# Softmax attentions of an even block: key-major scores with a running elementwise maximum in place of row maxima and probability transposes

## The chip, the cores and the metric

One core of a Trainium2 chip runs the whole program. The metric is the device time of one execution in microseconds (us). Three runs of the kernel before gave 3795.27, 3798.45 and 3806.0 us; the median is 3798.45 us.

## The reference, cut to what matters

The program is a stack of blocks over 1024 latent tokens and 256 context tokens: an even block (two attentions, A and B), an odd block (a convolution and attention D), a gated linear attention (GLA) and a feed-forward. Only the attentions A and B of the even block are touched. Both are grouped attentions, 8 query heads on 2 key heads, head size 64, in float32:

```
def gqa_attend(q, k, v, bias=None, sink=None):
    s = jnp.einsum("bqhgd,bkhd->bhgqk", q, k, preferred_element_type=jnp.float32) * ATTN_SCALE
    if bias is not None:
        s = s + bias
    if sink is not None:
        sink_col = jnp.broadcast_to(sink.astype(jnp.float32)[None, :, :, None, None], s.shape[:-1] + (1,))
        p = jax.nn.softmax(jnp.concatenate([s, sink_col], axis=-1), axis=-1)[..., :-1]
    else:
        p = jax.nn.softmax(s, axis=-1)
    return jnp.einsum("bhgqk,bkhd->bqhgd", p.astype(v.dtype), v)
```

In A every latent query sees all 1280 keys (1024 latent, 256 context). In B a block of 128 latent queries sees the 256 context keys and the keys of its own block and its two neighbours, within a band of 128 positions, and each head has a sink. The context queries see the 256 context keys. Each output is multiplied by silu of a gate, and the result goes into the out projection.

## The kernel before

Activations lie feature-major: partitions are features, columns are tokens. `QK` holds four query tiles (heads t and t+4 in the two halves of the partitions of tile t) and one key tile; `VE` holds V token-major, 128 tokens by 128 features for each of 10 token tiles; `G` holds the gates and takes the result. `even_half("evA")` projects A's tensors, `attention("A")` runs, then `even_half("evB")` and `attention("B")`, then the out projection `evO` and its residual. PE waits at the end of each attention until its last output is in `G` (`mixed`), so the two attentions are stages with nothing of their neighbours beside them.

An attention is a list of units, one for each block of 128 queries and head: 64 latent and 16 context units. A unit of A has these parts, with the line of the program for each:

- L668, PE: scores, queries stationary, the keys in chunks of up to 512 columns moving. The contraction has all 128 rows, since the keys of the other head's half are zero (`KZ`, two key copies, padded by GpSimd).
- L1298, DVE: the negated maximum of the 1280 scores of each query (in B L1313 adds the mask and takes the maximum in one pass, L1317 brings in the sink).
- L1007, ACT: exp with that maximum as bias; it also gives the row sum.
- L683, PE: ten 128x128 transposes of the probabilities into PSUM; L1274 on DVE and L1015 on ACT copy them back to SBUF.
- L696, PE: ten products, a transposed probability tile stationary, 64 columns of V moving.
- after 8 units: L1266 and L1267 divide by the sums, L718 transposes, L1282 multiplies into the gate.

`attention_plan` spreads the parts of a unit over steps, and each engine walks the same list of steps in its own order. Each engine executes its queue strictly in the order written; a wait on a semaphore holds all that stands behind it.

In hardware each float32 product is two passes (two weight loads, two streams of the moving columns), so the trace shows 2 records for each `matmul`. A transpose is one pass.

Of the kernel before, what the change touches and what calls it, by code (L numbers as in the profile page):

```python
# [120 lines left out]

def program(nc, wall, wdown, wglr, wgate2, vec, xl_in, xc_in, consts, ropes, bmask, dmask, rpb, out):
    with ExitStack() as ctx:
        def sb(name, shape):
            return ctx.enter_context(nc.sbuf_tensor(name, shape, F32))

        def sem(name):
            return ctx.enter_context(nc.semaphore(name))
# [11 lines left out]
        ST = sb("softmax_stats", [P, 2, 4, 8])  # L140
# [3 lines left out]
        ARENA = 41760  # L144
# [91 lines left out]
        keys_ready = sem("keys_of_each_half_ready")  # L236
# [73 lines left out]
        KZ = [QK[:, 4, :], area(39936, TOK)]  # L310

        def unit_a(qt, h, ctx_q):
            kz = KZ[h // 4]
            qcol = (LAT if ctx_q else 0) + qt * P
            u = {"h": h, "q": QK[:, h % 4, qcol:qcol + P]}
            vs = slice(64 * (h // 4), 64 * (h // 4) + 64)
            if ctx_q:
                u["chunks"] = [(0, kz[:, LAT:TOK], CTX)]
                u["v"] = [VE[:, QT + i, vs] for i in range(2)]
                u["span"] = (0, CTX)  # L320
            else:
                u["chunks"] = [(c, kz[:, c:c + n], n) for c, n in ((0, 512), (512, 512), (LAT, CTX))]
                u["v"] = [VE[:, i, vs] for i in range(TOK // P)]
                u["span"] = (0, TOK)
            u["mask"] = None
            u["nt"] = len(u["v"])
            u["gate"] = (qcol, qcol + P)
            return u

        BM = area(SCR + 4 * 640 + BANK, 1152)  # L330

        def unit_b(qt, h, ctx_q):
            u = unit_a(qt, h, ctx_q)
            if not ctx_q:
                kz = KZ[h // 4]
                vs = slice(64 * (h // 4), 64 * (h // 4) + 64)
                lo, hi = max(qt - 1, 0), min(qt + 2, QT)
                w = (hi - lo) * P
                u["chunks"] = [(BANK - w, kz[:, lo * P:hi * P], w),
                               (BANK, kz[:, LAT:TOK], CTX)]  # L340
                u["span"] = (BANK - w, BANK + CTX)
                u["v"] = [VE[:, i, vs] for i in list(range(lo, hi)) + [QT, QT + 1]]
                u["nt"] = len(u["v"])
                u["mask"] = BM[:, 640:1152] if qt == QT - 1 else BM[:, (128 if qt == 0 else 0):640]
            return u
# [4 lines left out]
        def unit_d(qt, h):  # L350
# [13 lines left out]

        att_units = {
            "A": [unit_a(q, h, False) for q in range(QT) for h in range(HEADS)]
            + [unit_a(q, h, True) for q in range(2) for h in range(HEADS)],
            "B": [unit_b(q, h, False) for q in range(QT) for h in range(HEADS)]
            + [unit_b(q, h, True) for q in range(2) for h in range(HEADS)],
            "D": [unit_d(q, h) for q in range(QT) for h in range(HEADS)],  # L370
        }
        att = {}
        for name, units in att_units.items():
            width = {"A": TOK, "B": 640, "D": D_LOCAL + CTX}[name]
            base = SCR if name != "D" else 14336
            at = {"units": units, "plan": attention_plan(units, HEADS),
                  "P": area(base, 2, width), "PT": area(base + 2 * width, 2, width),
                  "ON": area(base + 4 * width, BANK),
                  "gate": (lambda a, b: G[:, 0:4, a:b]) if name == "A" else
                          (lambda a, b: G[:, 4:8, a:b]) if name == "B" else  # L380
                          (lambda a, b: DG[:, :, a:b]),
                  "sink": name == "B"}

            at["tb"] = [6 * BANK] if name == "A" else [6 * BANK, 2 * BANK]
            at["t_free"] = [sem(f"att{name}_t_free{i}") for i in range(len(at["tb"]))]
            for s in ("scores", "maxed", "exped", "t_ready", "pv", "normed", "sink_in", "sink_out", "mixed"):
                at[s] = sem(f"att{name}_{s}")
            att[name] = at
# [51 lines left out]
        def _(sp):  # L440
# [13 lines left out]
            for g in range(NW):  # L454
                if g == MOD0:
                    sp.dma_start(ROPE, ropes).then_inc(rope_in, 16)
                if g == GBASE["evO"]:

                    sp.wait_ge(qk_done, 10)
                    sp.dma_start(BM, bmask).then_inc(bmask_in, 16)  # L460
                load_weight(g)
# [19 lines left out]
        def _(pool):  # L481
# [4 lines left out]

            pool.memset(KZ[1][0:64, :], 0.0).then_inc(pool_done, 1)
            for n in range(2):
                pool.wait_ge(qk_done, 5 * (n + 1))
                pool.tensor_copy(KZ[1][64:128, :], KZ[0][64:128, :]).then_inc(pool_done, 1)  # L490
                pool.wait_ge(pool_done, 2 * n + 2)
                pool.memset(KZ[0][64:128, :], 0.0).then_inc(pool_done, 1)
                pool.wait_ge(pool_done, 2 * n + 3)
                pool.nop().then_inc(keys_ready, 1)

            pool.wait_ge(att["B"]["mixed"], 10)
# [45 lines left out]
            pool.wait_ge(pool_done, 6)  # L542
# [7 lines left out]
        def _(pe):  # L550
# [171 lines left out]

            even_half("evA", True)
            pe.wait_ge(qk_done, 5)
            pe.wait_ge(keys_ready, 1)
            pe.wait_ge(v_ready, 10)
            attention("A", TINDEX[("evB", "qk", 0)])
            pe.wait_ge(att["A"]["exped"], len(att["A"]["units"]))
            pe.wait_ge(att["A"]["mixed"], 10)
            even_half("evB", False)  # L730
            pe.wait_ge(qk_done, 10)
            pe.wait_ge(keys_ready, 2)
            pe.wait_ge(v_ready, 20)
            attention("B", TINDEX[("evO", "res", 0)])
            pe.wait_ge(att["B"]["mixed"], 10)
# [170 lines left out]
        def _(act):  # L906
# [110 lines left out]

            even_half("evA", True)
            attention("A")
            even_half("evB", False)  # L1020
            attention("B")
# [112 lines left out]
        def _(dve):  # L1134
# [84 lines left out]
            def even_half(ph, first):  # L1219
# [17 lines left out]
                for i in range(TOK // P):  # L1237
                    t, o = ready(ph, "v", i)
                    if not first and i == 0:
                        dve.wait_ge(att["A"]["pv"], 80)  # L1240
# [82 lines left out]
            link(dve.tensor_scalar(NSINK[:, :], vcol("sink", 0, 8), -1.0, None, ALU.mult))  # L1323
            even_half("evA", True)
            attention("A")
            even_half("evB", False)
            dve.wait_ge(bmask_in, 16)
            attention("B")

            def residual(ph, gated, next_norm):  # L1330
                for m in range(KT):
                    t, o = ready(ph, "res", m)
                    if gated is None:
# [64 lines left out]
            dve.wait_ge(pool_done, 7)  # L1398
# [150 lines left out]
```

## Time and profile before

| | |
|---|---|
| median of 3 runs | 3798.45 us (3795.27 to 3806.0) |
| span of the profiled execution | 3802.8 us |
| PE busy | 3571.5 us, 94% of the span |
| DVE, ACT, GpSimd busy | 1217.7, 693.9, 132.7 us |
| attention A, from its first score to the next projection | 266.32 to 661.06: 394.7 us |
| attention B, likewise | 862.5 to 1062.37: 199.9 us |
| mean granted TensorE clock | 0.944 of 2.4 GHz |

The page gives a span for the profiled execution and no other time for it; the span is 4.35 us above the median of the runs. In the page "PE" is the matmul stream, "PEld" the weight load that overlaps it, and "PEclk" the clock that was granted, as a share of 2.4 GHz. A chain of waits is the work that ended last, followed back. The stages are told apart by the lines of their instructions.

### The profile page before, as it was taken

The numbers are of one execution on the slowest core, as the hardware profiler recorded it, in microseconds if no ns is written. First come the engines' busy times: TensorE is split into PE (matmuls) and PEld (weight loads), VectorE is DVE, ScalarE is ACT, GpSimd is POOL, SyncE is SP. The second block draws the span as 40 slices with busy tenths as digits, with TensorE's granted clock in tenths as the row PEclk, the third lists the DMA queues.
The fourth block names the chain that finished last, engine by engine and source line by source line (L and its number), as shares of the span: only waits on it lengthen the run. The fifth ranks groups of instructions, "written<-read, shape, count | busy, mean of one in ns | idle before, by whom it ended". The sixth has DMA issues, their size and how long they took to land.

```text
span 3802.8 us, 30250 instructions
## 1 busy us (share of the span) xinstructions
PE 3571.5 (94%) x12890; PEld 2018.7 (53%) x12890; DVE 1217.7 (32%) x1582; ACT 693.9 (18%) x1109; POOL 132.7 (3%) x143
## 2 busy tenths in 40 slices
PE   7899999999999899999999598999798999999997
PEld 4557777568866444446884233446343444444443
DVE  3724444206611329514661511002513222221002
ACT  3114443004400200014440122010101111110000
POOL 0000000000000000006320000000000000000000
PEclk9999999999988899999999799985699999999998
DMA  6000000010012110104111001100010111110011
GB/s 215 23 28 1 1 1 1 28 62 18 1 56 77 55 33 34 33 28 104 39 32 33 18 17 44 39 28 1 6 39 28 39 39 39 39 54 31 31 46 44
DMA packets 37477, 141.02 MB, mean 37 GB/s; under 512 B 4864, under 2 KB 5120, under 8 KB 35680
## 3 DMA queue, kind: packets, MB, share of 16 engines
q1 hardware_dynamic: 31104, 121.61, 9.7%
q0 software_dynamic: 6240, 17.47, 1.9%
q8 instruction: 103, 1.69, 0.2%
q14 instruction: 30, 0.25, 0.0%
HBM read 134.87 MB, written 6.82 MB: 37 GB/s over the span
## 4 chain that ended last, share of the span: by engine, by line
PE 92%; DVE 5%; ACT 1%; DMA 1%; issue 0%; SPq 0%; POOL 0%; DVEq 0%; ACTq 0%; POOLq 0%
PE ps L567 49%; PE ps L668 8%; PE ps L899 8%; PE ps L696 8%; PE ps L683 4%; PE ps L825 3%; PE ps L853 2%; PE ps L753 2%; DVE arena L1154 2%; PE ps L620 2%; PE ps L864 2%; DMA arena<-in_wall 1%; PE ps L643 1%; PE ps L602 1%; PE ps L583 1%
## 5 line engine op out<-in xcount | busy, mean ns | idle before, releaser
L567 PE MATMUL ps<-arena 128*128 128x512 f32 (+1 forms) x4512 | 1884.8, 581 | 54.3 <-DVE arena L1178 20.9
L567 PEld LDWEIGHTS ps<-arena 128*128 128x128 f32 x4512 | 873.9, 194 | 1062.0 <-issue 1032.1
L696 PEld LDWEIGHTS ps<-arena 128*128 128x128 f32 x2912 | 359.5, 192 | 14.8 <-issue 3.7
L696 PE MATMUL ps<-arena 128*128 128x64 f32 x2912 | 359.0, 270 | 2.6 <-DVE arena L1267 2.3
L899 PE MATMUL ps<-arena 128*128 128x512 f32 x704 | 302.3, 592 | 0.0
L668 PE MATMUL ps<-arena 128*128 128x512 f32 (+2 forms) x704 | 282.8, 485 | 5.9 <-ACT arena L1007 3.8
L683 PEld LDWEIGHTS ps<-consts,arena 128*128 128x128 f32 x1456 | 178.3, 144 | 138.4 <-issue 76.2
L683 PE MATMUL ps<-consts,arena 128*128 128x128 f32 x1456 | 239.5, 276 | 3.2 <-DVE arena L1274 2.0
L899 PEld LDWEIGHTS ps<-arena 128*128 128x128 f32 x704 | 133.8, 190 | 168.4 <-issue 168.4
L1274 DVE COPY arena<-ps 128x512 f32<-128x512 f32 (+1 forms) x224 | 146.2, 653 | 240.2 <-PE ps L683 239.7
L1444 DVE SCALAR_TENSOR_TENSOR arena<-ps,vectors,arena 128x1023 f32<-128x1023 f32 x44 | 56.4, 1283 | 461.3 <-ACT arena L1124 461.3
L1037 ACT ACTIVATE arena<-ps 128x1024 f32<-128x1024 f32 (+2 forms) x58 | 49.1, 846 | 586.0 <-PE ps L567 442.8
L1372 DVE SCALAR_TENSOR_TENSOR x_ctx<-arena,vectors,x_ctx 128x1024 f32<-128x1024 f32 x120 | 154.2, 1285 | 4.3
L1015 ACT ACTIVATE arena<-ps 128x512 f32<-128x512 f32 (+2 forms) x240 | 107.2, 447 | 258.5 <-PE ps L683 258.5
L1124 ACT ACTIVATE arena<-ps,vectors 128x1024 f32<-128x1024 f32 x44 | 53.0, 1204 | 541.6 <-PE ps L567 541.6
L1007 ACT ACTIVATE arena<-arena,softmax_stats 128x896 f32<-128x896 f32 (+2 forms) x128 | 118.1, 923 | 166.1 <-DVE softmax_stats L1311 91.8
L936 ACT ACTIVATE arena<-x_lat 128x1024 f32<-128x1024 f32 x48 | 50.5, 1052 | 525.0 <-DVEq L1342 509.4
L668 PE MATMUL ps<-arena,x_ctx 128*128 128x512 f32 (+2 forms) x384 | 132.6, 430 | 9.1 <-ACT arena L1007 7.4
L1298 DVE TENSOR_REDUCE softmax_stats<-ps 128x1 f32<-128x1280 f32 (+1 forms) x80 | 102.1, 1276 | 120.9 <-PE ps L668 120.5
L1334 DVE TENSOR_TENSOR x_lat<-ps,x_lat 128x1024 f32<-128x1024 f32 x16 | 19.6, 1225 | 365.8 <-PE ps L899 281.8
L825 PE MATMUL ps<-arena 128*128 128x512 f32 x256 | 113.8, 605 | 5.8 <-DMA arena<-in_wall 5.8
L1154 DVE RECIPROCAL arena<-arena 128x1024 f32<-128x1024 f32 (+1 forms) x15 | 109.5, 7300 | 19.2 <-ACT arena L940 19.2
(150 smaller groups left out, 2141.0 us busy)
## 6 DMA issues: line engine op xcount, KB each, us to landing
arena<-in_wall SPq DMA_DIRECT2D x188, 512.0 KB, 3.5
arena<-expanded_bias POOLq DMA_DIRECT2D x80, 160.0 KB, 3.9
arena<-in_wdown SPq DMA_DIRECT2D x8, 1408.0 KB, 6.1
x_lat<-in_xl_in SPq DMA_DIRECT2D x4, 1024.0 KB, 10.1
out<-x_lat SPq DMA_DIRECT2D x8, 512.0 KB, 3.0
expanded_bias<-in_rpb POOLq DMA_DIRECT2D x1, 2560.0 KB, 18.6
x_ctx<-in_dmask POOLq DMA_DIRECT2D x5, 320.0 KB, 3.5
x_ctx<-in_xc_in SPq DMA_DIRECT2D x4, 256.0 KB, 11.3
```

What stands on the lines that cost most here:

```text
L567: mm = pe.matmul(ps[:, o + c:o + c + n], W[:, g % WSLOTS, k, :], rhs(k, c, n), start=(k == 0), stop=(k == KT - 1))
L668: mm = pe.matmul(ps[:, o + c:o + c + n], u["q"], k, start=True, stop=True)
L683: mm = pe.transpose(ps[:, tb + x * P:tb + (x + 1) * P], at["P"][:, u % 2, (j + x) * P:(j + x + 1) * P], IDENT)
L696: mm = pe.matmul(ps[:, OB + u["h"] * 64:OB + u["h"] * 64 + 64], at["PT"][:, v % 2, j * P:(j + 1) * P], u["v"][j], start=(j == 0), stop=(j ...
L825: mm = pe.matmul(ps[:, o:o + 512], HG[:, k, i * P:(i + 1) * P], W[:, :, k, :], start=(k == 0), stop=(k == KT - 1))
L899: mm = pe.matmul(ps[:, o + c:o + c + n], WD[m % 2][:, k, :], ACTV[:, k, c:c + n], start=(k == 0), stop=(k == DOWN_K - 1))
L1007: act.activation(at["P"][:, u % 2, 0:c1 - c0], src, ACT.Exp, bias=ST[:, g % 2, 1, h:h + 1], accum_out=ST[:, g % 2, 2, h:h + 1]).then_inc(a ...
L1015: act.activation(at["PT"][:, u % 2, j * P:(j + n) * P], ps[:, tbank(at, tg):tbank(at, tg) + n * P], ACT.Copy)\
L1154: link(dve.reciprocal(rs, rs))
L1274: dve.tensor_copy(at["PT"][:, u % 2, j * P:(j + n) * P], ps[:, tbank(at, tg):tbank(at, tg) + n * P])\
L1298: dve.tensor_reduce(nm, ps[:, o + c0:o + c1], AX_X, ALU.max, negate=True).then_inc(at["maxed"], 1)
L1372: link(dve.scalar_tensor_tensor(acc, U[:, j, k:k + LAT], V[:, w + k:w + k + 1], acc, ALU.mult, ALU.add))
```

## The change

Attentions A and B are written anew as `soft_attention`; attention D keeps the old code. Scores are made key-major once: 128 keys on the partitions, and 8 heads times 128 queries as 1024 columns. An item is one block of queries with one tile of 128 keys: A has 84 items in 10 groups (8 groups of 10, 2 of 2), B has 42 items (6 groups of 5, 2 of 4, 2 of 2). For an item:

- PE (L805): two products of 64 contraction rows and 512 columns, one in each half of the array's rows, for the heads of the two key heads. Nothing is padded, so `KZ` and GpSimd's copies and memsets go.
- ACT (L1156): copy of the 1024 columns from PSUM into a ring of SBUF buffers (14 in A, made of the residual `XL` and free space, 9 in B). For the masked items of B (14 of 42) DVE adds the mask instead.
- DVE (L1500): elementwise maximum of this item and the running `KEY_MAX`, both in SBUF, for all but a group's first item.
- after a group's last maximum: PE (L781) transposes the 8 tiles of `KEY_MAX`, in two halves through one PSUM bank, DVE (L1513) reduces each half to negated maxima, PE (L792) spreads them with 8 transposes over all partitions in PSUM.
- DVE (L1507): adds the spread negated maximum (PSUM) to the item (SBUF), in place.
- ACT (L1165): exp in place.
- GpSimd (L536): running sum `PROB_SUM` of the items, both operands in SBUF.
- PE (L823): four products with V stationary (64 columns, two in each half of the array's columns) and 256 probability columns moving.
- once for each group: PE (L834) 8 products for the denominators, DVE reciprocal, PE (L844) 8 products that spread it, ACT (L1148) copy of the output, DVE (L1537, L1541) two multiplications into the gate.

`XL` and `XC` are overwritten by the rings and by `KEY_MAX` and `PROB_SUM`, so they are loaded again: 2 MB after A, 3 MB after B. The order is that of `group_plan`. In a step, `F` makes an item (score, copy, maximum) and `B` handles an item of the group before (shift, exp), with `PV` two steps later.

```
+def group_plan(sizes):
+    items = [(g, j) for g, n in enumerate(sizes) for j in range(n)]
+    first = [sum(sizes[:g]) for g in range(len(sizes) + 1)]
...
+    for n, (g, j) in enumerate(items):
+        steps[n]["F"] = n
+        at = max(at + 1, first[g + 1] - 1 + 2)
+        steps[at]["B"] = n
+        steps[at + 2]["PV"] = n
+        if j == 0:
+            steps[first[g + 1]]["MT"] = g
+            steps[at]["NB"] = g
+        if j == sizes[g] - 1:
+            steps[at + 3]["OE"] = g
+            steps[at + 3]["DEN"] = g
+            steps[at + 4]["MIX"] = g
```

The queue of ACT (the rows are the copy and the exp; `OE` stands ahead of the copy):

```
+                    if "F" in st and not at["is_masked"][st["F"]]:
+                        n = st["F"]
+                        act.wait_ge(at["st"], n + 1)
...
+                        act.activation(ring[n % len(ring)], ps[:, o:o + 2 * BANK], ACT.Copy).then_inc(at["filled"], 1)
...
+                    if "B" in st:
+                        n = st["B"]
+                        act.wait_ge(at["shifted"], n + 1)
+                        p = ring[n % len(ring)]
+                        act.activation(p, p, ACT.Exp).then_inc(at["exped"], 1)
```

The queue of DVE:

```
+                        if j:
+                            dve.wait_ge(*in_ring(at, n))
...
+                            dve.tensor_tensor(KEY_MAX, one, p, ALU.max).then_inc(at["maxed"], 1)
+                    if "B" in st:
+                        n = st["B"]
+                        g, j = items[n]
+                        if j == 0:
+                            dve.wait_ge(at["bcast"], g + 1)
+                        p = ring[n % len(ring)]
+                        dve.tensor_tensor(p, ps[:, NM_BC:NM_BC + 1024], p, ALU.add).then_inc(at["shifted"], 1)
```

GpSimd's sums, and the products with V:

```
+                    pool.wait_ge(at["exped"], n + 1)
...
+                    pool.tensor_tensor(PROB_SUM, one, ring[n % len(ring)], ALU.add).then_inc(at["pooled"], 1)
...
+                        for kv in range(2):
+                            for half in range(2):
+                                r = slice(64 * half, 64 * half + 64)
+                                o = PV_O + 256 * kv
...
+                                mm = pe.matmul(ps[r, o:o + 256], VE[:, kt, 64 * kv:64 * kv + 64], heads,
```

The reloads stand in the queue of SP:

```
+                if g == GBASE["evB"] + WSLOTS:
+                    sp.wait_ge(soft["A"]["mixed"], 10)
+                    sp.dma_start(XL[:, 0:4, :], xl_in[:, 0:4, :]).then_inc(x_back[0], 16)
...
+                if g == GBASE["evO"] + WSLOTS:
+                    sp.wait_ge(soft["B"]["mixed"], 10)
+                    sp.dma_start(XCv, xc_in).then_inc(x_back[1], 16)
+                    sp.dma_start(XL[:, 4:8, :], xl_in[:, 4:8, :]).then_inc(x_back[1], 16)
```

ACT's queue at the start of attention A, before (exp L1007 of a unit waits for its maximum, L1015 copies transposed probabilities):

```order
L1007 ACTIVATE arena,softmax_stats<-ps,softmax_stats 128x1280 [waits attA_maxed] x2
L1015 ACTIVATE arena<-ps 128x512 [waits attA_t_ready]
L1015 ACTIVATE arena<-ps 128x256 [waits attA_t_ready]
L1007 ACTIVATE arena,softmax_stats<-ps,softmax_stats 128x1280 [waits attA_t_ready,attA_maxed]
L1015 ACTIVATE arena<-ps 128x512 [waits attA_t_ready]
```

And now (L1156 is the copy of scores, L1165 the exp; `attA_shifted` is given by DVE's L1507, `attA_st` by PE's scores):

```order
L1156 ACTIVATE x_lat<-ps 128x1024 [waits attA_st] x8
L1156 ACTIVATE arena<-ps 128x1024 [waits attA_st] x4
L1165 ACT_TABLE_LOAD
L1165 ACTIVATE x_lat<-x_lat 128x1024 [waits attA_shifted]
L1156 ACTIVATE arena<-ps 128x1024 [waits attA_st]
L1165 ACTIVATE x_lat<-x_lat 128x1024 [waits attA_shifted]
L1156 ACTIVATE arena<-ps 128x1024 [waits attA_st]
```

The copies of the first group stand alone at the front; from there on each exp stands ahead of the next copy.

DVE's queue at the same place, before (L1298 the maximum of a unit, L1274 a copy of transposed probabilities):

```order
L1298 TENSOR_REDUCE softmax_stats<-ps 128x1 [waits attA_scores] x2
L1274 COPY arena<-ps 128x512 [waits attA_t_ready]
L1298 TENSOR_REDUCE softmax_stats<-ps 128x1 [waits attA_scores]
L1274 COPY arena<-ps 128x512 [waits attA_t_ready]
L1298 TENSOR_REDUCE softmax_stats<-ps 128x1 [waits attA_scores]
```

And now, around the first group's end (L1500 the maximum, L1507 the shift; `attA_filled` is given by ACT's copy, `attA_bcast` by PE's L792):

```order
L1513 TENSOR_REDUCE softmax_stats<-ps 128x4 [waits attA_max_t] x2
L1520 ISA [waits attA_reduced]
L1500 TENSOR_TENSOR x_ctx<-arena 128x1024 [waits attA_max_t,attA_filled]
L1507 TENSOR_TENSOR x_lat<-ps,x_lat 128x1024 [waits attA_bcast]
L1500 TENSOR_TENSOR x_ctx<-x_ctx,arena 128x1024 [waits attA_maxed,attA_filled]
L1507 TENSOR_TENSOR x_lat<-ps,x_lat 128x1024
```

Each maximum, which waits for ACT's copy of the same step, stands ahead of the shift, for which ACT's exp of the same step waits.

## Rows read from the trace of the kernel before

**Rows 1.** The page's parts 1 and 2: engines, and the span in 40 slices
```profile
PE 3571.5 (94%) x12890; PEld 2018.7 (53%) x12890; DVE 1217.7 (32%) x1582; ACT 693.9 (18%) x1109; POOL 132.7 (3%) x143
...
PEclk9999999999988899999999799985699999999998
```

**Rows 2.** Stages: PE, PEld, DVE, ACT, POOL busy, granted clock, DMA share, GB/s
```profile
266.32:661.06 394.74, 383.93 (x2472) 292.70 (x2473) 167.58 (x190) 157.68 (x289) 0.00 (x0) 1.00 0.01 2
862.50:1062.37 199.87, 192.50 (x1337) 165.43 (x1336) 134.84 (x355) 80.00 (x218) 0.00 (x0) 1.00 0.02 6
```

**Rows 3.** Chain of waits in A, 480 to 486 us: start, us, engine, line
```profile
480.22 1.06 PE ps L696 x10
481.28 0.91 PE ps L668 x2
482.20 0.44 PE ps L683 x4
482.63 0.86 PE ps L668 x2
483.49 0.58 PE ps L683 x4
484.07 0.43 PE ps L668 x2
484.51 1.06 PE ps L696 x10
```

**Rows 4.** Groups by line and form: DVE, ACT and GpSimd operations nearest to the new ones
```profile
L1164 DVE TENSOR_TENSOR arena<-arena 128x1024 f32<-128x1024 f32 x28 | 34.3, 1225 | 2.8
L1334 DVE TENSOR_TENSOR x_lat<-ps,x_lat 128x1024 f32<-128x1024 f32 x16 | 19.6, 1225 | 365.8 <-PE ps L899 281.8 <-PE ps L567 84.0
L1037 ACT ACTIVATE arena<-ps 128x1024 f32<-128x1024 f32 x28 | 28.7, 1024 | 368.6 <-PE ps L567 368.6
L1082 ACT ACTIVATE arena<-arena 128x1024 f32<-128x1024 f32 x4 | 4.2, 1057 | 0.0
L1274 DVE COPY arena<-ps 128x512 f32<-128x512 f32 x192 | 132.7, 691 | 226.9 <-PE ps L683 226.9
L531 POOL TENSOR_TENSOR arena<-arena,x_ctx 128x640 f32<-128x640 f32 x40 | 60.9, 1552 | 6.6 <-DMA arena<-expanded_bias 6.6
L490 POOL COPY arena<-arena 64x1280 f32<-64x1280 f32 x2 | 2.5, 1250 | 694.7 <-DVE arena L1217 694.7
```

**Rows 5.** Same view: DVE's masked maxima, in D (L1306) and in B (L1313)
```profile
L1306 DVE CUSTOM_DVE_ANT_0 arena<-ps,arena 128x640 f32<-128x640 f32 x64 | 52.8, 825 | 25.2 <-PE ps L668 16.0 <-POOL arena L531 7.9 <-DVE arena L1282 1.3
L1313 DVE CUSTOM_DVE_ANT_0 arena<-ps,arena 128x640 f32<-128x640 f32 x48 | 39.6, 825 | 0.9 <-DVE arena L1282 0.9
```

**Rows 6.** Chain of waits, hand-overs between DVE and ACT
```profile
159.42 1.50 DVE arena L1150
160.92 0.03 issue
160.95 0.02 DVEq L1152
160.98 0.02 issue
161.00 1.28 ACT arena L940
162.28 0.03 issue
162.31 8.16 DVE arena L1154
```

**Rows 7.** Chain of waits at the start of GLA: transposes, then 64-row products
```profile
2537.91 1.08 PE ps L838 x8
...
2540.18 1.81 PE ps L838 x8
...
2543.29 2.04 PE ps L853 x6
2545.33 1.04 PE ps L864 x4
2546.38 1.15 PE ps L853 x2
```

**Rows 8.** Stages of and around GLA, columns as in Rows 2
```profile
2533.00:2543.00 10.00, 5.09 (x33) 3.94 (x31) 0.00 (x0) 5.09 (x5) 0.00 (x0) 0.87 0.16 52
2543.00:2680.00 137.00, 136.71 (x377) 89.09 (x377) 30.06 (x63) 7.63 (x15) 0.00 (x0) 0.50 0.00 0
2680.00:2720.00 40.00, 20.27 (x33) 7.78 (x32) 26.90 (x14) 10.59 (x11) 0.00 (x0) 0.67 0.00 0
2720.00:2760.00 40.00, 33.39 (x64) 13.92 (x65) 25.64 (x13) 5.18 (x5) 0.00 (x0) 0.81 0.05 14
```

**Rows 9.** Chain of waits: the out projection after B, with two-column products (L620)
```profile
859.00 3.47 PE ps L620 x32
1062.37 19.14 PE ps L567 x48
```

**Rows 10.** The page's part 6: KB for each, median us from issue to landing
```profile
x_lat<-in_xl_in SPq DMA_DIRECT2D x4, 1024.0 KB, 10.1
```

More of the change, by code:

```diff
@@ L119, in attention_plan @@
     return steps
+def group_plan(sizes):
+    items = [(g, j) for g, n in enumerate(sizes) for j in range(n)]
+    first = [sum(sizes[:g]) for g in range(len(sizes) + 1)]
+    steps = [dict() for _ in range(len(items) + 24)]
+    at = -1
+    for n, (g, j) in enumerate(items):
[10 more added lines that the diff above has]
+            steps[at + 4]["MIX"] = g
+    while not steps[-1]:
+        steps.pop()
+    return items, first, steps
 def program(nc, wall, wdown, wglr, wgate2, vec, xl_in, xc_in, consts, ropes, bmask, dmask, rpb, out):
@@ L330, in program @@
[L330 to L345, printed above, removed]
+        MASK_PREV, MASK_NEXT = area(SCR + 6656, P), area(SCR + 6656 + P, P)
@@ new lines, in program, with group_a @@
+        RING_A = [XL[:, k, :] for k in range(KT)] + [area(SCR + 1024 * i, 1024) for i in range(6)]
+        RING_B = [XL[:, k, :] for k in range(4, KT)] + [area(SCR + 1024 * i, 1024) for i in range(5)]
+        KEY_MAX, PROB_SUM = XC[:, 0:1024], XC[:, 1024:2048]
+        O_EVAC = area(SCR + 6144, BANK)
+        def group_a(qt, ctx_q):
+            c0 = (LAT if ctx_q else 0) + qt * P
+            return {"q": (c0, c0 + P), "keys": [(i, None) for i in ((QT, QT + 1) if ctx_q else range(QT + 2))]}
@@ L363, in unit_d @@
             return u
[L365 to L371, printed above, removed]
+        S_T, NM_BC, PV_O, MISC = 0, 4 * BANK, 6 * BANK, 7 * BANK
@@ new lines, in program @@
+        lat_ctx = [(q, False) for q in range(QT)] + [(q, True) for q in range(2)]
+        soft = {}
+        for name, groups, ring, g_rows in (("A", [group_a(*x) for x in lat_ctx], RING_A, 0),
+                                           ("B", [group_b(*x) for x in lat_ctx], RING_B, 4)):
+            items, first, plan = group_plan([len(gr["keys"]) for gr in groups])
+            at = {"groups": groups, "items": items, "first": first, "plan": plan, "ring": ring, "g_rows": g_rows,
+                  "sink": name == "B"}
+            for x in ("st", "filled", "masked", "maxed", "max_t", "reduced", "neg_max", "bcast", "shifted", "exped", "pooled",
+                      "pv", "o_out", "den", "recip", "r_bcast", "scaled", "mixed", "sink_in", "sink_out"):
+                at[x] = sem(f"att{name}_{x}")
+            at["is_masked"] = [groups[g]["keys"][j][1] is not None for g, j in items]
+            at["max_before"] = [first[g] - g for g in range(len(groups) + 1)]
+            at["misc"] = []
+            for st in plan:
+                at["misc"] += [("MT", st["MT"], 0), ("MT", st["MT"], 1)] if "MT" in st else []
+                at["misc"] += [("DEN", st["DEN"], 0)] if "DEN" in st else []
+                at["misc"] += [("MIX", st["MIX"], 0)] if "MIX" in st else []
+            soft[name] = at
@@ new lines, in in_ring, with pooled_upto, misc_free @@
+        def in_ring(at, n):
+            k = sum(at["is_masked"][:n + 1])
+            return (at["masked"], k) if at["is_masked"][n] else (at["filled"], n + 1 - k)
+        def pooled_upto(at, n):
+            g, j = at["items"][n]
+            return at["max_before"][g] + max(j, 1)
+        def misc_free(at, use):
+            i = at["misc"].index(use)
+            if i == 0:
+                return None
+            kind, g, h = at["misc"][i - 1]
+            return (at["reduced"], 2 * g + h + 1) if kind == "MT" else (at["recip" if kind == "DEN" else "scaled"], g + 1)
```

248 lines of the change are left out of this document (193 added, 55 removed).

## The prediction, made before the change was run

> **What bounds the kernel now.** I read the page's shares first: PE is busy 94% of the span, DVE 32%, ACT 18%, GpSimd 3% [rows 1]. Then the two stages that the change touches. A takes 394.7 us with PE busy for 383.9, B 199.9 us with 192.5; the granted clock is 1.00, the upper of its two levels, in both [rows 2]. The chain of waits inside A names PE alone: one unit is 1.06 us of products with V, 0.91 + 0.86 + 0.43 of scores, 0.44 + 0.58 + some 0.23 of transposes, and a little more where pieces overlap, some 6.1 us for one head and one block of queries [rows 3]. So A and B are PE-bound, and DVE and ACT are idle for half of the time and more.
>
> **What PE gains.** A pass of 512 columns takes 0.43 us [rows 3], a product two passes, 0.87 us. An item needs 2 score products and 4 products of 256 columns. If the two halves of the array run at the same time, that is 0.87 + 0.87 = 1.75 us; if not, 3.5. Three 64-row products of 256 columns took 2.04 us at half clock [rows 7, 8]; one after another their six passes would be 6 x 0.43 = 2.6, in pairs 4 x 0.43 = 1.7 plus a start. So row halves do overlap. For column halves no row exists: 0.87 to 1.74, and I take 0.87 by the row for row halves. A group adds 8 + 8 transposes, 1.08 us for each eight [rows 7], 16 passes of two columns at 0.108 [rows 9] and 16 of 128 columns at about the same: 5.6 us. A group of 10 items costs PE 23 us, where 8 units cost 49 before. On PE alone A would be halved.
>
> **What takes PE's place.** The orders of ACT and DVE decide. In a step of A, ACT does copy(n), then exp(b); DVE does maximum(n), then shift(b). Maximum(n) needs copy(n); exp(b) needs shift(b); and copy(n+1) stands behind exp(b) in ACT's queue. So the four run one after the other, round and round, though they are on two engines: copy, maximum, shift, exp, copy. Their lengths: copy 1.024, exp 1.057, maximum 1.225 (two SBUF operands), shift 1.225 (one from PSUM) [rows 4]. The sum is 4.53 us; hand-overs cost 0.02 to 0.03 [rows 6]. I take 4.55 us for a step. PE's 1.75 us hide in it.
>
> **A, summed.** The first group is filled without exps: 0.9 + 2 x 1.0 + 9 maxima x 1.225 = 14 us. Its maximum is finished by 4 transposes 0.58, a reduction of 512 columns (0.69, as the copy of that size [rows 4]), both again, and the spreading 1.08: 4 us. The plan then has 73 steps with a copy and an exp: 73 x 4.55 = 332. At the seven later group borders the first item has no maximum (saves 1.2), but the next scores queue on PE behind the spreading, which waits for the reductions: from a group's last maximum to the end of the second exp after it I get 11.0 us against 11.4 in plain steps. The output copies on ACT (0.6 for each group) give that back, and I count both as nothing. At the end 11 items have only shift, exp and sum: 9 sums of GpSimd at 2.4 us = 22, then denominators, spreading and two multiplications, 5. Sum: 14 + 4 + 332 + 27 = 377 us, 18 less than before.
>
> **B, summed.** A middle group has 5 items. First, masked: mask 1.2, shift 1.2, two reductions and transposes 2.6, sink 0.3, spreading 1.1, next scores 0.9, less what overlaps: 6.7. Second: copy, maximum, shift 3.5. Third, masked: mask, maximum, shift on DVE 3.7, the exp beside it. Fourth and fifth: 4.5 each. With hand-overs, output copy and gates 24.2; six of them 145. The two groups of 4 take 30 together (the first is the fill), the two of context queries 21, the end 17. Sum 213 us, 13 more than before: short groups pay the border, which A pays once in ten items.
>
> **Edits with one answer.** `KZ`'s copies go: they were off the path; nothing. The reloads: 2 MB after A has 70 us of projection before the next weight behind it in SP's queue is needed; nothing. After B 3 MB must land before the first residual, 19.1 us later [rows 9]; 1 MB took 10.1 us beside three others [rows 10], so some 15 us: hidden, or 2 us at worst. By these sums alone the change is worth -5 us.
>
> **GpSimd beside DVE.** The sums are new: 640 elements took 1.55 us, 1024 scale to 2.48; with the 384 more at a plain copy's rate (0.98 ns an element) 1.93 [rows 4]. I take 2.4. A sum starts when an exp ends, and the next maximum is due one copy, 0.97 us, later. Both read two operands from SBUF. No row shows such a pair: DVE's masked maximum took 0.825 us in D, where GpSimd's adds ran part of the time, and 0.825 in B, where they did not [rows 5], but it takes one operand from SBUF. So the cost lies between nothing and a maximum that waits for the whole rest of the sum, 2.4 - 0.97 = 1.45 us. In A 56 maxima meet a sum: 0 to 81 us. In B the third item of a group meets it with 2.3 and two others with 1.45, 5.2 a group, 39 in all. I take the upper end; since the nearest row only clears one-operand work, this is a choice, and the largest in the sum: +120.
>
> By the Trainium skill, "SBUF — State Buffer", "Who interferes with whom", a DVE instruction with two SBUF inputs contends with a GpSimd instruction that reads SBUF, and the one that starts first blocks the other for its whole length. By that rule the upper end holds; without it the sum would be 120 us lower. No run so far shows it.
>
> **The clock.** With a step of 4.55 to 6 us PE is busy 40 to 50% of A at the upper clock. At the start of GLA PE alternated 1.08 us of transposes with 1.03 us of ACT: the mean clock of those 10 us is 0.87, the last eight transposes took 1.81 us, and it stayed at 0.50 (1.2 GHz) for the next 137 us though PE was busy throughout; where PE was 51% and 83% busy afterwards it was 0.67 and 0.81 [rows 7, 8]. So I expect the lower level in most of A and part of B. That costs at borders, where transposes, spreading and the next scores are on the chain: 2.6 us for each of 18 groups, 47 us; in B PE's own work at half clock (5 x 4.0 + 11.2 = 31) also passes the chain's 29. Between 0 and 60 us; I take 45.
>
> A pair of 64-row passes between full-array ones takes 1.15 us at half clock, where the streams need 2 x 0.43 [rows 7]. For that 0.3 I count twice 0.3 a step at half clock; it is in the 4.0. The Trainium skill, "TensorEngine Tiling (Array Packing)", "Key Properties", says that a change of tiling mode drains the engine, which speaks against alternating scores and products with V; the trace agrees in kind. Without it PE's step at half clock would be 3.5, and the sum would be the same to 5 us.
>
> **Sum.** 3802.8 - 5 + 120 + 45 = 3963 for the profiled execution; that lies 4.35 us above the median of the runs: 3958, rounded to 3960 us, A near 485 and B near 275.
>
> **Rivals.** (1) Contention is nothing and the clock stays up: 3802.8 - 5 - 4 = 3793 us, no change; for it speaks the masked maximum, unmoved beside GpSimd [rows 5], against it every stretch with PE busy for half of the time, none of which kept the upper clock [rows 8]. It decides at the maximum: if it stays 1.23 us beside sums, this or the next holds. Chance 0.12. (2) Contention nothing, clock low: PE needs 10 x 4.0 + 11 = 52 us a group in A at half clock against 48 of the chain, 31 against 27 in B; +47 and up to 65, against which a busy PE may win its clock back: 3880. Chance 0.14. (3) Column halves do not overlap and the clock is low: PE's step is 5.8, a group of A 69 us against 60, one of B 40 against 29: 3960 + 70 + 70 = 4100. Chance 0.08. (4) Faster: the round of four is not closed, because ACT's copy gets ahead of the exp or the two engines slide against each other. It decides by whether copy(n+1) starts before exp(b) ends. Then DVE is the bound: a group of A is 9 maxima, 10 shifts, 2 reductions and 2 multiplications, 26 us, A is 261 and B about 180: 3645. The queues as written speak against it; I may have read them wrongly. Chance 0.08. (5) My forecast, contention with a clock between its levels, 3915 (clock up) to 3990: 0.58.
>
> **How the numbers follow.** A measurement of this kernel can tell about 0.3%, 11 us. The range 3785 to 4060 leaves out rival 4, most of rival 3 and part of rival 1 below it: 0.2. Faster: rival 4 and a third of rival 1, 0.12. Same: 0.05. Slower: 0.83.
>
> **What would show it.** Right: in A ACT's exps wait for DVE's L1507 and DVE's maxima for ACT's L1156 or last 2.5 us and more, PE busy below 60% at the upper clock, a period of about 6 us. The chain of waits in A runs DVE and ACT in turn. Wrong: maxima of 1.23 us that start at the end of the copy (no contention), steps of 2.5 us (no round), PE in the chain for most of A (rival 3), or GpSimd's sums much off 2.4 us.

## The result and the profile after

The changed kernel takes 3975.47 us (median of 4 runs, 3972.27 to 3977.02), the kernel before 3797.88 us (median of 4). The ratio is 1.0465, with a 95% interval of 1.0451 to 1.048: it is 4.65% slower. The forecast was 3960 us.

The page of the changed kernel, parts 1 and 2, to be set beside [rows 1]:

```profile
PE 3507.8 (88%) x11554; PEld 1830.1 (46%) x11554; DVE 1341.3 (34%) x1414; ACT 706.8 (18%) x871; POOL 376.9 (9%) x244
...
PEclk9996666899777889999999979996599999999998
```

PE lost 64 us of work and DVE gained 124, GpSimd 244. The granted clock fell in slices 4 to 7 (A) and 11 to 13 (B). The same two stages as in [rows 2], by the same rule (first score to the next projection); columns as there:

```profile
264.37:748.40 484.03, 322.80 (x1489) 158.43 (x1489) 272.57 (x208) 173.17 (x179) 174.25 (x74) 0.70 0.00 1
945.88:1224.34 278.46, 192.20 (x985) 110.82 (x984) 153.48 (x169) 79.03 (x91) 75.77 (x32) 0.75 0.01 4
```

A went from 394.7 to 484.0 us (+89.3), B from 199.9 to 278.5 (+78.6). Together that is +167.9, and the span grew from 3802.8 to 3970.5, +167.7. So nothing was won or lost outside the two attentions: the reloads of `XL` and `XC` and the projections are where they were.

Where [rows 3] had PE alone, the chain of waits in A now has DVE and ACT in turn (start, us, engine, line; L1500 is the maximum, L1507 the shift, L1165 the exp, L1156 the copy):

```profile
380.43 1.01 ACT x_lat L1156
381.44 0.02 issue
381.46 2.56 DVE x_ctx L1500
384.03 1.15 DVE x_lat L1507
385.18 0.02 issue
385.20 0.04 ACT x_lat L1165
385.24 0.92 issue
386.16 1.01 ACT x_lat L1156
```

One step is 386.16 - 380.43 = 5.73 us: copy 1.01, maximum 2.56, shift 1.15, exp 0.96 and the hand-overs. It is the round of four, with a maximum that lasts 2.56 us instead of 1.225 [rows 4]. The timeline of the same step (start, us, engine, line, form, idle time before it) shows what stands beside it:

```profile
380.60 2.35 POOL L536 TENSOR_TENSOR x_ctx<-x_ctx,x_lat 128x1024 f32<-128x1024 f32 x1 [3.38 <-ACT x_lat L1165]
381.46 2.56 DVE L1500 TENSOR_TENSOR x_ctx<-x_ctx,x_lat 128x1024 f32<-128x1024 f32 x1 [2.03 <-ACT x_lat L1156]
```

GpSimd's sum ends at 382.95, the maximum at 384.02. DVE needs 1.07 us from the end of the sum.

### The profile page after: what moved, and what is told of

It is laid out like the page before. It is cut to its first block, busy times and chain, and to the rows that moved or that the text cites. A ratio compares the mean times of both kernels' runs of the same rounds, so it can differ in the third digit from the quotient of the medians.

```text
span 3970.5 us, 27274 instructions
## 1 busy us (share of the span) xinstructions
PE 3507.8 (88%) x11554; PEld 1830.1 (46%) x11554; DVE 1341.3 (34%) x1414; ACT 706.8 (18%) x871; POOL 376.9 (9%) x244
## 4 chain that ended last, share of the span: by engine, by line
PE 80%; DVE 12%; ACT 3%; issue 3%; POOL 1%; DMA 1%; SPq 0%; DVEq 0%; ACTq 0%; POOLq 0%
PE ps L611 47%; PE ps L1021 8%; DVE x_ctx L1500 4%; PE ps L947 3%; PE ps L712 2%; PE ps L740 2%; PE ps L975 2%; PE ps L664 2%; PE ps L875 2%; DVE arena L1303 2%; PE ps L986 2%; PE ps L834 1%; PE ps L823 1%; DVE x_lat L1507 1%; PE ps L727 1%
## 5 line engine op out<-in xcount | busy, mean ns | idle before, releaser
L611 PEld LDWEIGHTS ps<-arena 128*128 128x128 f32 x4512 | 872.5, 194 | 1061.7 <-issue 1029.2
L1021 PEld LDWEIGHTS ps<-arena 128*128 128x128 f32 x704 | 133.8, 190 | 168.4 <-issue 168.4
L805 PE MATMUL ps<-arena 64*128 64x512 f32 x504 | 181.8, 812 | 3.0 <-ACT arena L1101 1.4
L823 PE MATMUL ps<-x_lat,arena 128*64 128x256 f32 x544 | 98.3, 499 | 77.7 <-ACT x_lat L1165 47.4
L823 PE MATMUL ps<-arena 128*64 128x256 f32 x464 | 88.6, 519 | 53.2 <-ACT arena L1148 31.8
L536 POOL TENSOR_TENSOR x_ctx<-x_ctx,x_lat 128x1024 f32<-128x1024 f32 x48 | 113.1, 2357 | 105.7 <-ACT x_lat L1165 103.4
L1500 DVE TENSOR_TENSOR x_ctx<-x_ctx,x_lat 128x1024 f32<-128x1024 f32 x48 | 94.3, 1964 | 83.3 <-ACT x_lat L1156 82.4
L823 PEld LDWEIGHTS ps<-x_lat,arena 128*64 128x64 f32 x544 | 42.8, 171 | 150.0 <-ACT x_lat L1165 108.2
L740 PEld LDWEIGHTS ps<-arena 128*128 128x128 f32 x896 | 110.3, 192 | 3.1
L740 PE MATMUL ps<-arena 128*128 128x64 f32 x896 | 107.6, 271 | 0.0
L1165 ACT ACTIVATE x_lat<-x_lat 128x1024 f32<-128x1024 f32 x68 | 71.8, 1056 | 184.2 <-DVE x_lat L1507 183.8
```

Of the source, the lines that this page charges most:

```text
L536: pool.tensor_tensor(PROB_SUM, one, ring[n % len(ring)], ALU.add).then_inc(at["pooled"], 1)
L611: mm = pe.matmul(ps[:, o + c:o + c + n], W[:, g % WSLOTS, k, :], rhs(k, c, n), start=(k == 0), stop=(k == KT - 1))
L740: mm = pe.matmul(ps[:, OB + u["h"] * 64:OB + u["h"] * 64 + 64], at["PT"][:, v % 2, j * P:(j + 1) * P], u["v"][j], start=(j == 0), stop=(j ...
L805: mm = pe.matmul(ps[:, o:o + BANK], QK[r, 4, kt * P:(kt + 1) * P], QK[r, 0:4, c0:c1], start=True, stop=True)
L823: mm = pe.matmul(ps[r, o:o + 256], VE[:, kt, 64 * kv:64 * kv + 64], heads, start=(j == 0 and kv == 0), stop=(j == len(groups[g]["keys"]) - 1),
L1021: mm = pe.matmul(ps[:, o + c:o + c + n], WD[m % 2][:, k, :], ACTV[:, k, c:c + n], start=(k == 0), stop=(k == DOWN_K - 1))
```

## Experiments

All on the program as a whole; e1 to e6 are single executions, the others medians (the kernel before ranged from 3793.7 to 3807.5 us over all its executions, so a few us of a total say nothing). "Group" is the time from one spreading (L792) to the next in the middle of A, where a group has 10 items; "step" is a plain step there (in e7 and e8 that of half of a group; later steps there take 2.94, the pace of PE).

| | total us | A | B | group | step |
|---|---|---|---|---|---|
| before | 3797.9 | 394.7 | 199.9 | | |
| changed kernel | 3975.5 | 484.0 | 278.5 | 57.8 | 5.74 |
| e1: GpSimd's sum 8 columns wide | 3879.2 | 420.2 | 254.8 | 49.8 | 4.40 |
| e2: shift ahead of the maximum | 3791.3 | 362.5 | 223.7 | 41.0 | 3.31 |
| e3: both | 3697.9 | 289.4 | 203.1 | 31.1 | 2.27 |
| e4: scores issued three times | 3995.2 | 496.1 | 285.4 | 57.8 | 5.73 |
| e5: sum 512 columns wide | 3905.1 | 430.8 | 261.4 | 50.8 | 4.67 |
| e6: one of 8 denominator products | 3911.3 | 454.7 | 252.4 | 54.5 | 5.74 |
| e7: denominators on PE, shift first | 3745.3 | 313.8 | 221.9 | 33.7 | 2.27 |
| e8: A as in e7, B as before | 3723.8 | 313.5 | 200.2 | 33.7 | 2.27 |

### Is it GpSimd? e1 and e5

```diff
-pool.tensor_tensor(PROB_SUM, one, ring[n % len(ring)], ALU.add)
+pool.tensor_tensor(PROB_SUM[:, 0:8], one[:, 0:8], ring[n % len(ring)][:, 0:8], ALU.add)
```

> The changed kernel, with GpSimd's running sum L536 done on 8 of its 1024 columns (the denominators are wrong by that). Base: 3975 us, A 484.0, B 278.5, a step 5.74 us with maxima of 2.57. Theory (a maximum with two SBUF operands waits until the sum on GpSimd is over, and the four operations copy, maximum, shift, exp still run in turn): maxima all at 1.23 us, step 4.4 us; A 484 - 56 x 1.34 - some 15 at its end = 390 to 395, B 230 to 240, total about 3840. Rival (the maxima are long for another reason, such as ACT writing the ring beside them): maxima stay at 2.4 to 2.6, total 3970. Rival (no round of four): step falls to 2.5, A 260, total about 3700.

Measured: 3879.2 us, 96 less. The maxima of the kernel with the narrow sum (source rows: duration ns minimum, median, maximum):

```profile
L1500 DVE TENSOR_TENSOR x_ctx<-x_ctx,x_lat x48: 1224/1225/1226, 268.0 to 1071.8; 128x1024 f32<-128x1024 f32 x48
```

And of the changed kernel:

```profile
L1500 DVE TENSOR_TENSOR x_ctx<-x_ctx,x_lat x48: 1224/2404/2637, 268.8 to 1155.6; 128x1024 f32<-128x1024 f32 x48
```

Without the wide sums no maximum lasts longer than 1.227 us, so the stretch is GpSimd's doing. But the total stayed 39 us above what I expected: the sums cost 96 us, not 120 (88 in the two stages), and A and B without them are 420 and 255 us, not 390 to 395 and 230 to 240. Something else costs more than I had summed.

e5 asks how the loss goes with the sum's length. Only columns 0 to 511 are added.

> The changed kernel, GpSimd's running sum on 512 of its 1024 columns (the denominators are wrong by that). A sum of 512 should take 1.25 us (2.35 for 1024, 0.20 for 8). Theory (a maximum makes next to no progress while the sum runs, and 1.08 us after its end it is done): the sum ends 1.35 us after the exp, the maximum starts at 0.95 and ends at 2.4, so it lasts 1.45 to 1.5 us and a step 4.65 us; total 3885 to 3900, close to the kernel without sums (3879). Rival (the two share the reads, each slowed by the same factor while both run): the maximum of 2.57 beside 1.5 us of shared time has lost 1.34; with 0.4 us shared it loses 0.35, 1.58 us, step 4.75; the two differ in whether the maximum's end follows the sum's end by 1.08 us.

Measured: 3905.1 us, 5 above the expected range, and a step of 4.67, as expected. Timeline of one step:

```profile
412.07 1.29 POOL L536 TENSOR_TENSOR x_ctx<-x_ctx,arena 128x512 f32<-128x512 f32 x1 [3.39 <-ACT arena L1165]
412.94 1.50 DVE L1500 TENSOR_TENSOR x_ctx<-x_ctx,arena 128x1024 f32<-128x1024 f32 x1 [2.03 <-ACT arena L1156]
```

The rest of the sum at the maximum's start is 0.42 us here and 1.49 us with the full sum; the loss is 0.28 and 1.34. Both are the rest less some 0.15. The maximum ends 1.08 us after the sum's end in both. The changed kernel says the same over a range of rests: its 51 stretched maxima start 1.32 to 1.55 us before the end of a sum, and all end 1.08 to 1.09 us after it; none that overlaps a sum keeps its 1.225 us. So the maximum waits for the sum to end, with a first 0.15 us of its own that needs no waiting; the rival, two instructions that slow each other while both run, expected 1.58 us and a step of 4.75. The Trainium skill, "SBUF — State Buffer", "Who interferes with whom", calls the port pair that DVE shares with GpSimd an exclusive lock: the one that issues first has it for its whole instruction and the other is fully blocked. The traces agree to 0.15 us.

### Is it the order in DVE's queue? e2, e3 and e9

```diff
+if "B" in st:                     # shift, moved ahead of "F"
+    ...
+    dve.tensor_tensor(p, ps[:, NM_BC:NM_BC + 1024], p, ALU.add).then_inc(at["shifted"], 1)
 if "F" in st:
...
     dve.tensor_tensor(KEY_MAX, one, p, ALU.max).then_inc(at["maxed"], 1)
-if "B" in st:
-    ...
```

> The changed kernel, DVE's shift put ahead of the mask and maximum of the same step; same work, same result. Theory (round of four, contention with GpSimd): the round is opened, and what is left is that a maximum and a sum exclude each other: 1.23 + 2.35 = 3.6 us for a step. A 14 + 4 + 73 x 3.6 + 40 = 320 to 340, B about 230, total about 3780. Rival (contention alone makes the step, the order is innocent): A stays at 484, total 3975. Rival (with the round open PE at half clock is the bound, 10 x 4.0 + 11 = 52 us a group): A 440 to 450, total about 3920.

Measured: 3791.3 us, 184 less than the changed kernel. The shift needs nothing of the step's copy, so when it stands first, ACT's exp and DVE's maximum run side by side and the round of four is open. In the timeline of this kernel L1482 is the shift and L1507 the maximum:

```profile
345.77 8.98 POOL L536 TENSOR_TENSOR x_ctx<-x_ctx,x_lat 128x1024 f32<-128x1024 f32 x3 [2.85 <-ACT x_lat L1165]
346.79 2.43 DVE L1507 TENSOR_TENSOR x_ctx<-x_ctx,arena 128x1024 f32<-128x1024 f32 x1
...
349.14 1.21 DVE L1482 TENSOR_TENSOR x_lat<-ps,x_lat 128x1024 f32<-128x1024 f32 x1
350.28 2.25 DVE L1507 TENSOR_TENSOR x_ctx<-x_ctx,arena 128x1024 f32<-128x1024 f32 x1
```

In the plain steps GpSimd is now never idle, and a step is one sum and the blocking part of one maximum: 2.35 + 0.96 = 3.31. The sums are stretched too, to 3.15 us. The shift, with one operand from PSUM and one from SBUF, keeps its 1.21 us in the middle of GpSimd's work. A is 362.5 us and not the 320 to 340 expected. And not all of the 184 us is the round: the granted clock in A rises from 0.70 to 0.83, and 17 of the 20 groups' denominators (L834) take 1.9 to 2.4 us where 15 of 20 took 3.5 before, 1.6 us less for each on the path (see e6).

e3 joins both edits.

> Both edits: shift ahead of the maximum, and GpSimd's sum on 8 of 1024 columns (denominators wrong by that). Theory: DVE is the bound with 2.45 us for a step and 26 to 28 us for a group of ten; A about 260, B about 185, total about 3650; TensorE, 23 us of work in 28, mostly at its upper clock level. Rival (PE at half clock bounds): 52 us a group, A about 440, B about 250, total about 3900. If each edit alone gives what it should and both together no more than one, there is a third bound.

Measured: 3697.9 us, 48 more than expected, but 278 less than the changed kernel: 96 + 184 = 280, so the two losses add up, as far as single executions can say. A step is 2.27 us, DVE's own shift and maximum (1.06 + 1.21). A is 289 and not 260, as a group has 8.4 us beyond its ten steps.

e9 times e2.

> The kernel of e2_swap again, timed: DVE's shift of a step ahead of its maximum, nothing else changed against the changed kernel. One look gave 3791.3 us beside 3800.8 us for the kernel before. Expected 3785 to 3795 us, a ratio of 0.9965 to 0.9985 to the kernel before: the order of two instructions in DVE's queue is worth more than the whole loss of the change, and the change as it then stands is hardly worth anything. Rival: that look was a lucky one, and the ratio's interval takes in 1.

Measured: 3793.5 us (median of 10), ratio to the kernel before 0.9992, interval 0.9977 to 1.0006. The time is in the expected range, the ratio is not, and the interval takes in 1, as the rival said. With this order the new attention is worth no more than the old one: A gains 32 us, B loses 24.

### Is it the clock? e4

```diff
-for half in range(2):
+for half in (0, 1) * (3 if j >= 2 else 1):
```

> The changed kernel, the score products of every item but a group's first two issued three times (same values written again, so the result is the same): 3.5 us more PE streaming at half clock, 1.7 at full, in a step of 5.7. Theory (the lower clock level costs time only at group borders, where transposes, products with V, spreading and scores stand in the chain at 0.5): the mean granted clock of A rises from 0.70 to 0.9 and more, the border shrinks by some 4 us of 9, A 484 - 7 x 4 = 455, B 278.5 - 8 x 3 = 255 or, as PE's own work is near the bound in B, no change; total 3925 to 3955. Rival (the clock costs nothing): 3975. Rival (PE is already near the bound): slower, 4000 and more.

Measured: 3995.2 us, 20 more than the changed kernel, so my expectation fell; the last rival (PE near the bound, 4000 and more) is the nearest. The granted clock did rise, in A from 0.70 to 0.84:

```profile
266.40:762.49 496.09, 392.92 (x2000) 196.37 (x2001) 261.54 (x208) 174.19 (x179) 174.28 (x74) 0.84 0.00 2
```

But the plain steps stayed at 5.73 us, since PE is not in their chain, and the group at 57.8. The higher mean didn't reach the whole border: eight of A's ten denominators still took 3.5 us, as before. The first group, where PE sets the pace of the fill, became 10 us longer. So e4 shows that the clock is free in plain steps, and not what it costs at a border. A part of that is read from the changed kernel itself, whose borders come at either level. There a group whose opening spreading took 1.09 us lasts 56.95 us (three of the six), and one where it took 1.97 us 58.7: 1.8 us for the opening of a group. This isn't the whole price, since the denominators behind it ran at the lower level in both kinds.

### What is it at the borders? e6

Ten plain steps without contention are 44.0 us, but the group of e1 takes 48.65 us where its opening spreading runs at the upper clock. I had counted a border as nothing. The chain of waits of the changed kernel, after a border (L1148 is the output copy, L823 products with V, L834 the denominators, L536 the sum):

```profile
405.71 0.59 ACT arena L1148
406.30 0.14 issue
406.43 1.98 PE ps L823 x8
408.41 3.52 PE ps L834 x16
411.93 0.02 issue
411.95 0.02 POOLq L531
411.97 0.09 issue
412.06 2.35 POOL x_ctx L536
414.41 0.02 issue
414.43 0.04 ACTq L1154
414.47 0.04 issue
414.52 1.03 ACT x_lat L1156
```

`PROB_SUM` is a single buffer. GpSimd's first sum of a group waits until PE has read the last group's sum for the denominators (in the rows of L536, idle time of its engine in us and how often), and ACT's copy needs a ring buffer that this first sum frees:

```profile
  PE ps L834: 242.1, 17
```

So a border has a path ACT, PE, GpSimd, ACT of some 9 us that I had taken as hidden. e6 issues one denominator product in place of eight.

> The changed kernel, with PE's denominators L834 for 1 of 8 heads: 2 passes in place of 16 (the other heads divide by what is in PSUM, so the result is wrong). L834 took 3.5 us at the lower clock level in every group. Theory (after each border the chain runs through PE: output copy, products with V, denominators, and GpSimd, which may start the next group's sums only behind them, and whose sums free the ring): a group's period falls by 3.1 us from 57.8, A 484 to 462, B 278.5 to 255 or so; total about 3930. Rival (the denominators are hidden in steps of 5.7 us): 3975.

Measured: 3911.3 us, 64 less; A -29, B -26 (the rest lies outside the two stages, where nothing was changed). Groups that open at the upper clock take 54.0 us instead of 56.95, 3.0 less, which is just what L834 gave up (3.52 to 0.53). It is on the path in nearly all of the 20 borders: the chain of waits of the changed kernel passes through L834 at 18 of them, and so does that of e1, where the sums are narrow. How long it takes is a matter of the clock: 3.5 us for 15 of the 20 in the changed kernel, 1.9 at the upper level.

The same path explains a second thing. The late start of GpSimd after each border means that the first maxima of a group meet no sum: around the border above they start at 397.96, 402.36 and 407.24, and the first sum at 412.06. In A 43 of 74 maxima are longer than 1.4 us, in B 8 of 32.

### A version that gains: e7 and e8

Both losses come from the sum on GpSimd and from the order. e7 has the shift first; no work on GpSimd; the denominators as products of a stationary block of ones, which puts them on the same 64 rows as the outputs, so that no spreading of reciprocals is needed; one ACT copy for outputs and denominators; the transposes of the maximum in the banks of its spreading; and the groups of two context tiles first. The edits were not tried one by one.

```diff
-            prob_sums(soft["A"])
-            prob_sums(soft["B"])
...
+mm = pe.matmul(ps[r, o:o + 256], ONES[:, 0:64], heads,
+               start=(j == 0 and kv == 0), stop=(j == len(groups[g]["keys"]) - 1), ...)
...
-act.activation(O_EVAC, ps[:, PV_O:PV_O + BANK], ACT.Copy).then_inc(at["o_out"], 1)
+act.activation(OD_EVAC, ps[:, PV_O:PV_O + 2 * BANK], ACT.Copy).then_inc(at["o_out"], 1)
...
+dve.reciprocal(D_EVAC, D_EVAC).then_inc(at["recip"], 1)
```

> A kernel with the round opened and GpSimd taken out: shift ahead of the maximum, no running sum; PE makes the denominators with the products with V (ones of 128 x 64 stationary, the same 256 columns moving, 4 products more for an item), sinks are added by 8 small products, ACT copies both banks, DVE takes the reciprocal of 512 columns for a group (3.3 us); the maximum is transposed into the banks of the spread maxima, and the groups run from short to long. Right result. Theory (round and contention were the causes): DVE is the bound, 29.4 us of work for a group of ten, period 32 to 33; A 290 to 310, B 185 to 200, total 3680 to 3710, faster than the kernel before (3798). Rival (PE at its lower clock level bounds, 3 x 1.75 + 0.6 = 5.8 us an item): A 480 and more, total above 3950.

Measured: 3745.3 us, ratio to the kernel before 0.9846 (0.983 to 0.9862). It beats both kernels, but by less than expected: A is 313.8 (290 to 310 expected) and B 221.9 (185 to 200). Its stages:

```profile
267.37:581.12 313.75, 274.91 (x1841) 139.62 (x1841) 243.20 (x208) 177.71 (x179) 0.00 (x0) 0.96 0.01 2
778.47:1000.41 221.94, 169.39 (x1162) 95.60 (x1161) 166.62 (x159) 83.28 (x91) 0.00 (x0) 0.89 0.02 5
```

And its chain of waits at a border (L763 scores, L781 products with V, L789 denominators, L742 transposes of the maximum, L1459 maximum, L1478 reciprocal):

```profile
412.34 1.06 PE ps L742 x8
413.40 1.01 PE ps L781 x8
414.42 0.86 PE ps L789 x8
...
417.36 1.01 PE ps L781 x8
418.37 0.86 PE ps L789 x8
419.23 1.08 PE ps L763 x4
...
427.50 1.23 DVE x_ctx L1459
428.72 3.27 DVE x_ctx L1478
```

An item costs PE 1.08 + 1.01 + 0.86 = 2.95 us, more than DVE's step of 2.27, so PE falls behind within a group and catches up at the border. Ten items and 2.1 us of transposes are 31.6 of the 33.7 us of a group: A is near PE's bound again. B has the same borders with half of the items, and a reciprocal of 3.35 us in each: 20 of them in the program are 67 us of DVE.

So B may be better left as it was.

> Attention A as in e7_pe_denominators (shift first, denominators on TensorE, groups short to long), attention B put back to the units of the kernel before (zero-padded keys, two passes of scores per head, transposed probabilities). e7's windows are 313.8 us for A (before 394.7) and 221.9 us for B (before 199.9). If B's loss in e7 is the cost of its short groups, as its period says, then A stays 314 and B goes back to 200, and the time is 3745 - 22 = 3723 us (3715 to 3732). Rival: B's 22 us in e7 came from the clock or the work around it (the reload of the residual, the projection ahead of it), not from its groups: then B stays above 210 and the time is 3735 us or more.

Measured: 3723.84 us, ratio to the kernel before 0.9808 (0.979 to 0.9825). The expectation of 3723 held, and both stages came back as added up:

```profile
267.40:580.91 313.51, 275.74 (x1831) 140.21 (x1829) 243.29 (x208) 176.03 (x178) 0.00 (x0) 0.95 0.00 1
775.07:975.23 200.16, 192.79 (x1338) 165.68 (x1337) 134.78 (x355) 79.91 (x218) 0.00 (x0) 1.00 0.06 22
```

## Why the prediction was right, point by point

The time, the two stages (485 and 275 forecast, 484.0 and 278.5 measured) and the signs in the trace came out. Some terms behind them did not, and two misses balance each other: the mechanism in the plain steps was right, the closeness of the total is luck.

- **The round of four: right.** 4.55 us was forecast for a step without contention, 4.40 is what e1 has. The exps wait for L1507, the maxima for L1156, as foreseen; e2 shows that the order of two instructions of DVE is worth 184 us, the higher clock that comes with it included.
- **Contention: right in kind, a third too large.** The wait of a single maximum was sized at 1.45 us and is 1.34. The count was wrong: 56 maxima in A, where 43 are stretched (DVE's 74 maxima take 147.4 us instead of 90.7, 57 us for the forecast 81), and 39 us in B, where it is 10. By e1 the two stages lose 64 and 24 us to the sums, 88 for the forecast 120; with what lies around them 93 of span. Not all of the 88 is waiting maxima: the end of A, where the forecast had the sums apart, is some 7 us shorter without them, and in B sums stand on the chain themselves for 9.5 us.
- **Borders: wrong.** "I count both as nothing" was the step that failed, and with it the sentence that the end of A costs 5 us behind the sums. Without contention A and B were summed to 377 and 213 us; e1 has 420 and 255, 85 more. The prediction's clock term covers 45 of that. e6 shows what was left out: the denominators, 3.5 us on PE at the lower level, stand between GpSimd, ACT and PE at nearly every border, and cutting them to one product gave 55 us in the two stages; in the chain of e1 they stand for 56 us. At the end of A three groups have their denominators one after the other. The chain from the last sum to the projection in the changed kernel (first and last rows):

```profile
721.20 2.35 POOL x_ctx L536
...
723.60 3.57 PE ps L834 x16
...
735.05 3.50 PE ps L834 x16
...
743.05 1.93 PE ps L834 x16
...
747.65 0.70 DVE arena L1541
748.35 0.04 issue
748.40 1.22 PE ps L611
```

  From 723.6 to 748.4 are 24.8 us, for which the sum had 5.
- **The clock: right that it falls, its price on the wrong pieces.** 2.6 us were forecast for each of 18 borders, for transposes, spreading and scores; for that part the group lengths of A say 1.8. But the denominators and the eight products with V ahead of them, which the forecast didn't have on the path, run at the lower level too: 3.5 us for 1.9 and 1.98 for 1.08. In the chain of the changed kernel 12 spreadings, 15 denominators and 11 such products stand at the lower level. My estimate from these rows is 12 x 1.8 + 15 x 1.6 + 11 x 0.9 = 56 us, for the forecast 45; every piece of PE on that chain put to its length at the upper level would give 83 us, as an upper bound. No run holds the clock up with all else unchanged. In plain steps it costs nothing (e4), as the prediction had it.
- **Balance.** Contention was 32 us too large, borders and clock together 40 too small (85 for 45). The total was right to 0.4% by that luck, and each stage to 1.3%.
- **Column halves overlap: right.** Eight records of L823, that is 8 passes of 256 columns, take 1.01 to 1.08 us at the upper clock and 1.90 to 1.98 at the lower, where one after another, at the 0.43 us that 512 columns take [rows 3], would be 8 x 0.215 = 1.7 and 3.4. Rival 3 is out. The two 64-row products of L805 take 1.08 at the upper level, where 0.87 was taken. PE's step at half clock, forecast at 4.0, is 2.0 + 1.9; of the 0.6 us in it for alternating between the two modes, 0.4 are there. In e7 the denominators (L789), which come right behind the products with V in the same mode, take 0.86 us for their eight records; the products with V, behind work in another mode, take 1.01 to 1.08. The Trainium skill, "TensorEngine Tiling (Array Packing)", "Key Properties", says that changing the tiling mode drains TensorE; that agrees in kind with these rows, and changes no term.
- **The rivals.** Rivals 1 and 2 needed maxima of 1.23 us beside sums; there are none where the two overlap. Rival 4 needed an open round. As an edit (e3) it gives 3698 us, where 3645 was summed with DVE as the only bound: again the border, 31.1 us a group instead of 26.
- **Reloads and `KZ`: right.** The two stages account for 167.9 of 167.7 us.

What stays open: how the 85 us of e1 divide between clock and queues at the borders. e6 was run with the wide sums alone, and e4 changed the clock and PE's work together. The chain names what stands on the path, not what a second path behind it would leave of the gain.

## What to carry to other kernels

Before an edit moves work from a busy engine to two idle ones, write down for one step what each instruction waits for and what stands ahead of it in its queue: two engines that are each half idle can still form one closed round, and the cure may be the order of two lines. A sum on GpSimd with both operands in SBUF isn't free beside a DVE instruction of the same kind: it costs DVE the rest of the sum, on the path. And price the border of a group as carefully as its steps, with each single buffer that three engines hand round; it decides whether short groups (here B) should be changed at all.

## What the runs showed of the hardware

- A DVE operation with two SBUF operands that starts beside a GpSimd sum ends 1.07 to 1.09 us after the sum's end, with a rest of 0.42 us (e5) as with rests of 1.32 to 1.55 us; alone it takes 1.225. Queued back to back, sum and maximum take 3.31 us for the pair, and both read as stretched (3.15 and 2.25 to 2.43 us). A DVE operation with one SBUF and one PSUM operand keeps 1.21 us beside GpSimd.
- GpSimd's sum of 1024 float32 columns takes 2.35 us, of 512 columns 1.27 us (median; 1.29 in the step shown), of 8 columns 0.20 us.
- Products whose stationary operand has 64 columns overlap in pairs, one in each half of the array's columns (eight passes of 256 columns in 1.01 to 1.08 us, not 1.7), as 64-row products do in the halves of its rows (four passes of 512 columns in 1.08 us, not 1.7).
- More work for PE raised the mean granted clock (0.70 to 0.84 in A) and gave nothing: PE was not in the chain of the plain steps, and eight of ten denominators at the borders still ran at the lower level (3.5 us; 1.9 at the upper).
